# Expert weights in contiguous runs, and a last expert pass by halves, in a hybrid decoder trunk

## Chip, cores and metric

The kernel runs on one core of a Trainium2 chip. The metric is device time in microseconds (us) of one execution; a kernel is run several times and the median is given. One more execution is recorded by the hardware profiler, and all rows below come from that one.

## What is computed

Two layers of a decoder act on 512 tokens of 1024 features, all in float32. Layer 0 mixes with a state-space head group and a gated recurrence, layer 1 with latent attention. Behind each mixer stands the same mixture of experts, and it fills most of the time:

```python
N_GROUPS = 8
EXPERTS_PER_GROUP = 8
...
    g_sel = jnp.argmax(g_logits, axis=-1)
...
    top_vals, top_idx = lax.top_k(e_in_group, TOP_K)
    gates = p_g[:, None] * jax.nn.softmax(top_vals, axis=-1)
...
    def expert_block(args):
        xb, e = args
        return (jax.nn.silu(xb @ w1[e]) * (xb @ w3[e])) @ w2[e]
...
    out = jnp.zeros((n_tok, dm), h.dtype).at[tok_sorted].add(
        g_sorted[:, None].astype(h.dtype) * y_disp[dest])
```

Each expert has two up matrices, w1 and w3 (1024 x 256, 1 MB each), and one down matrix w2 (256 x 1024, 1 MB). All 64 experts of a layer are read, whatever the tokens chose: 192 MB a layer.

## The kernel before

**Passes.** A layer's experts are worked off in 18 passes (NP = 18, `ORDER`). The 128 rows of a pass are four strips of 32 token places, one expert each, or in four of the passes two strips of 64 places with two experts. Turns t = 0 to 63 count the strips in the order of the passes; turns 0 to 5 are fixed experts, and from turn 6 on a list made by the routing (`elist`) names the expert. In each pass (functions `te_rows`, `te_up`, `te_hidden`, `te_down`, `te_combine`) TensorE transposes the gathered token rows, makes the up products of all strips into one PSUM bank (L1687, 8 steps k of 128 features each, w1 and w3 side by side as 512 columns), transposes the gated hidden rows (L1696), makes the down products in two column halves nh of 512 (L1713), and adds the result to the tokens with eight products by a one-hot matrix `back` (the combine, L1724; in the last pass L1736). ScalarE and VectorE do what stands between: SiLU (L1777), gate product (L1813), copy of the hidden rows (L1819), copies of the down product's halves to `yo` (VectorE L1826 the first, ScalarE L1784 the second), `pick`, which makes `back` (L1592), and the additions to x (L1802, in the last pass L1841).

**Weight loads.** The SP queue issues all weight loads, in the order of the program, and stops where a slot is not free. There are seven slots for up weights (four `ring` tiles, `wbuf`, `extra`, `region_a`) and six for down weights. In the order of a pass: the up loads of its turns (L1877, each waits until the up products that used the slot are over), then its down loads (L1882). `up_weights_load` issues w1 and w3 as two DMAs of 1 MB; each of the 128 partitions reads one run of 8 KB of each, since feature p*8 + k goes to partition p. A down load is one DMA with 8 KB to a partition. Turns 6 to 63 are loaded while the passes run; the slots of turns 0 to 5 are filled beforehand.

**The last pass.** Its four turns are 60 to 63. Turns 62 and 63 use up slots that the pass before it sets free. Their down weights come in column halves (L1887, `down_half_load`), each a DMA of 512 KB with two runs of 2 KB to a partition, the four first halves and then the four second halves, with semaphores `s_wl[l][0]` and `s_wl[l][1]`. `te_up` waits for all four up loads, runs 32 products (64 instructions), and the down products wait for the first and then the second halves. `te_combine_last` follows when both down halves are issued. The last additions go by column halves. In layer 0 the next stage then transposes x (L241) and makes the attention's input projection (L938); in layer 1 the rows of x are stored.

**Gathers.** The GpSimd queue gathers the token rows of a pass (4 KB each, rows without a token left out) one pass ahead.

Of the kernel before, what the change touches and what calls it, by code (L numbers as in the profile page):

```python
# [96 lines left out]
def hybrid_decoder(nc, a, out):  # L97
    ctx = ExitStack()
    with ctx:
# [128 lines left out]
        def norm_transposes(n, c):  # L228
            TE.wait_ge(s_h, TC * RANK[n] + c + 1)
            hs = h[:, c, :].rearrange("p (q k) -> p k q", k=KC)  # L230
            for k in range(KC):
                last = TE.transpose(ps[:, nbank(n, c) + k // 4, (k % 4) * P:(k % 4 + 1) * P], hs[:, k, :], ident)
            last.then_inc(s_tr, 1)

        def raw_tensor():

            for c in range(TC):
                TE.wait_ge(s_ca, 8 * NP if c else 8 * NP - 2)
                xs = x[:, c, :].rearrange("p (q k) -> p k q", k=KC)
                for k in range(KC):  # L240
                    last = TE.transpose(ps[:, UBANK[2 * c + k // 4], (k % 4) * P:(k % 4 + 1) * P], xs[:, k, :], ident)  # L241
                last.then_inc(s_tr, 1)
# [1108 lines left out]
        w13 = [ring[b][:, 0:2, :] for b in range(RING)]  # L1351
        w13 += [v.rearrange("p (a n) -> p a n", a=2) for v in (wbuf[:, 0:4096], extra[:, :], rega[:, :])]
# [6 lines left out]
        UP_TURNS = [UP_SLOT.count(b) for b in range(7)]  # L1359
# [39 lines left out]
        s_w13 = [sem(f"s_w13{b}") for b in range(SLOTS + 1)]  # L1399
        s_hb = [sem(f"s_hb{l}") for l in range(2)]  # L1400
# [3 lines left out]
        def keep_clock(n):  # L1404

            for _ in range(n):
                TE.matmul(ps[:, 7, :], ident, tcount, start=True, stop=True)

        def route_tensor(l):
# [4 lines left out]
            TE.wait_ge(s_rw, 48 * l + 48)  # L1414
# [216 lines left out]
        def h_block(c, k):  # L1631
            return h[:, c, :].rearrange("p (q k) -> p k q", k=KC)[:, k, :]

        def xin_block(j, k):
            return xin[j].rearrange("p (q k) -> p k q", k=KC)[:, k, :]

        def up_weights(b, k):
            return w13[b].rearrange("p a (k f) -> p k a f", k=KC)[:, k, :, :]

        def hid_block(v, f):  # L1640
            return v.rearrange("p (q f) -> p f q", f=FC)[:, f, :]
# [57 lines left out]
        def te_down(n):  # L1699
# [7 lines left out]
            for nh in range(2):  # L1707
                if q == NP - 1:
                    TE.wait_ge(s_wl[l][nh], 64)
                for f in range(FC):  # L1710
                    at = f * D + nh * 512
                    for r, t in strip_slots(q):
                        last = TE.matmul(ps[r, 6 + nh, :], hidT[:, f, r], w2[t % SLOTS][:, at:at + 512],  # L1713
                                         start=f == 0, stop=f == FC - 1)
                last.then_inc(s_dn, 1)
# [13 lines left out]
        def te_combine_last(l):  # L1729

            n = NP * l + NP - 1
            TE.wait_ge(s_sel, n + 1)
            for nh in range(2):
                TE.wait_ge(s_yl[l][nh], 1)
                for c in range(TC):
                    TE.matmul(ps[:, LAST[4 * nh + c], :], back[:, c, :], yo[:, nh * 512:(nh + 1) * 512],  # L1736
                              start=True, stop=True).then_inc(s_cb, 1)

        def moe_tensor(l):
            te_rows(NP * l)  # L1740
            for q in range(NP):
# [14 lines left out]
                if q == NP - 1:  # L1756
                    te_combine_last(l)
# [46 lines left out]
        def moe_vector(l):  # L1804
# [38 lines left out]
            for q in range(NP):  # L1843
                n = NP * l + q
                gated(n)
# [12 lines left out]
                pick(n)  # L1858
# [415 lines left out]
```

## Time and profile before

| | us |
|---|---|
| median of 3 runs (1451.61 to 1454.38) | 1452.4 |
| span of the profiled execution | 1453.8 |
| layer 0 mixer and routing | 0 to 245 |
| layer 0 experts | 245 to 717 |
| layer 1 mixer and routing | 717 to 980 |
| layer 1 experts | 980 to 1449, then the store |

TensorE is PE, VectorE DVE, ScalarE ACT, GpSimd POOL; SPq is the queue of SP. In a table by stretch, PEclk is the granted TensorE clock as a share of 2.4 GHz (0.50 is 1.2 GHz), and the DMA share is the mean busy share of the core's 16 DMA engines (packets that overlap in the record can make it a little over 1). "issue" is time in which the profile shows no reason to wait. In the profile a float32 product counts as two instructions, so 32 products are x64.

### The profile page before, as it was taken

What the parts mean: (1) busy time and instruction counts of PE and PEld (TensorE: products, weight loads), DVE (VectorE), ACT (ScalarE), POOL (GpSimd) and SP (SyncE); (2) the same over time, 40 slices, a digit from 0 to 9 for tenths busy, and PEclk for the clock granted to TensorE, in tenths of its full rate; (3) what the DMA queues carried; (4) which work ended last, traced back from release to release, by engine and by line L of the source; (5) the groups of instructions that cost most, each with busy time, mean ns of one, the idle gap of its engine ahead of it and who ended that gap; (6) DMA issues with size and microseconds to landing.
All of it is one profiled execution on the core that took longest, in us unless ns stands there. A gap on an engine that the chain in (4) does not pass through costs nothing.

```text
span 1453.8 us, 16769 instructions
## 1 busy us (share of the span) xinstructions
PE 1217.5 (84%) x6400; PEld 560.4 (39%) x6400; DVE 606.9 (42%) x1195; ACT 255.8 (18%) x515; POOL 77.5 (5%) x79
## 2 busy tenths in 40 slices
PE   6989999795886886877899999998967877877895
PEld 5556445232332332332464566463322322322231
DVE  7999026452232232233216584254522332332242
ACT  5245112000000000000246653120000000000000
POOL 2013001100000000000000000000000000000000
PEclk9999999998898898899899999999988988988998
DMA  6100937999999999999600215359999999999995
GB/s 231 58 1 31 368 125 292 419 421 419 420 421 419 420 421 412 421 407 400 230 22 37 78 54 229 148 203 391 420 420 420 421 419 420 420 416 419 417 404 209
DMA packets 77732, 447.09 MB, mean 308 GB/s; under 512 B 10376, under 2 KB 12568, under 8 KB 29137
## 3 DMA queue, kind: packets, MB, share of 16 engines
q1 hardware_dynamic: 69536, 428.54, 72.2%
q0 software_dynamic: 6096, 11.09, 2.1%
q10 hardware_dynamic: 2016, 6.34, 1.1%
q8 instruction: 54, 0.88, 0.2%
q14 instruction: 30, 0.24, 0.0%
HBM read 449.49 MB, written 6.29 MB: 314 GB/s over the span
## 4 chain that ended last, share of the span: by engine, by line
PE 50%; DMA 36%; DVE 7%; SPq 4%; issue 2%; ACT 1%; DVEq 0%; POOLq 0%; ACTq 0%
DMA ring<-in_moe_w 21%; PE ps L1687 18%; DMA region_a<-in_moe_w 12%; PE ps L1046 4%; SPq L1877 3%; PE ps L1724 3%; PE ps L938 3%; PE ps L958 2%; PE ps L369 2%; PE ps L962 2%; PE ps L485 2%; PE ps L445 2%; PE ps L1713 2%; PE ps L1032 1%; DMA scr<-hrow,blkidx 1%
## 5 line engine op out<-in xcount | busy, mean ns | idle before, releaser
L1687 PE MATMUL ps<-ring,region_b 128*32 128x512 f32 (+1 forms) x1216 | 305.9, 685 | 92.5 <-DMA ring<-in_moe_w 55.4
L1724 PE MATMUL ps<-region_b 128*128 128x512 f32 x544 | 242.5, 599 | 2.8 <-ACT region_b L1784 2.8
L1687 PE MATMUL ps<-wbuf,region_b 128*32 128x512 f32 x288 | 163.6, 733 | 72.6 <-DMA ring<-in_moe_w 71.2
L1802 DVE TENSOR_TENSOR x<-ps,x 128x512 f32<-128x512 f32 x272 | 188.0, 691 | 55.1 <-PE ps L1724 51.8
L1813 DVE TENSOR_TENSOR scr<-scr,ps 128x256 f32<-128x256 f32 x36 | 15.2, 421 | 467.7 <-ACT scr L1777 467.7
L1687 PEld LDWEIGHTS ps<-ring,region_b 128*32 128x32 f32 (+1 forms) x1216 | 78.3, 129 | 242.7 <-issue 241.9
L1687 PE MATMUL ps<-extra,region_b 128*32 128x512 f32 x288 | 163.6, 733 | 0.0
L1724 PEld LDWEIGHTS ps<-region_b 128*128 128x128 f32 x544 | 100.6, 190 | 145.3 <-issue 138.8
L1687 PE MATMUL ps<-region_a,region_b 128*32 128x512 f32 x256 | 145.0, 731 | 0.0
L1713 PE MATMUL ps<-ring,scr 128*32 128x512 f32 (+1 forms) x704 | 123.6, 596 | 15.9 <-DVE scr L1819 12.7
L1777 ACT ACTIVATE scr<-ps 128x256 f32<-128x256 f32 x36 | 13.8, 383 | 478.0 <-PE ps L1687 478.0
L1687 PEld LDWEIGHTS ps<-wbuf,region_b 128*32 128x32 f32 x288 | 36.1, 131 | 138.9 <-issue 136.7
L1713 PE MATMUL ps<-wbuf,scr 128*32 128x512 f32 (+1 forms) x320 | 72.6, 596 | 7.1 <-DVE scr L1819 7.1
L1771 ACT ACTIVATE region_b<-ps 128x512 f32<-128x512 f32 x36 | 21.5, 597 | 241.5 <-PE ps L1672 241.5
L1826 DVE COPY region_b<-ps 128x512 f32<-128x512 f32 x36 | 24.9, 691 | 75.3 <-PE ps L1713 75.3
L369 PE MATMUL ps<-region_b,wbuf 128*128 128x512 f32 x128 | 55.8, 594 | 0.0
L1713 PEld LDWEIGHTS ps<-ring,scr 128*32 128x32 f32 (+1 forms) x704 | 31.3, 113 | 62.7 <-issue 44.2
L1784 ACT ACTIVATE region_b<-ps 128x512 f32<-128x512 f32 x36 | 21.5, 597 | 149.5 <-PE ps L1713 149.5
L493 DVE TENSOR_TENSOR x<-ps,x 128x512 f32<-128x512 f32 x16 | 11.0, 690 | 77.3 <-PE ps L485 44.5
L1652 POOL DMA_INDIRECT scr<-hrow,blkidx x18 | 18.1, 1005 | 413.4 <-PE ps L1672 328.2
L1687 PEld LDWEIGHTS ps<-extra,region_b 128*32 128x32 f32 x288 | 36.0, 131 | 0.0
L369 PEld LDWEIGHTS ps<-region_b,wbuf 128*128 128x128 f32 x128 | 24.1, 190 | 30.1 <-issue 29.9
(329 smaller groups left out, 1558.1 us busy)
## 6 DMA issues: line engine op xcount, KB each, us to landing
ring<-in_moe_w SPq DMA_DIRECT2D x232, 1024.0 KB, 22.5
wbuf<-in_moe_w SPq DMA_DIRECT2D x76, 1024.0 KB, 19.7
extra<-in_moe_w SPq DMA_DIRECT2D x36, 1024.0 KB, 22.4
region_a<-in_moe_w SPq DMA_DIRECT2D x32, 1024.0 KB, 25.0
ring<-in_moe_w SPq DMA_DIRECT2D x16, 512.0 KB, 13.1
wbuf<-in_ev_w_in SPq DMA_DIRECT2D x3, 2048.0 KB, 14.9
wbuf<-in_ev_w_out SPq DMA_DIRECT2D x2, 2048.0 KB, 14.9
hrow<-region_a ACTq DMA_DIRECT2D x8, 512.0 KB, 11.5
```

Of the source, the lines that this page charges most:

```text
L369: last = TE.matmul(ps[:, bank, :], w[:, k, m * P:(m + 1) * P], hT[:, k, :], start=k == 0, stop=k == KC - 1)
L445: TE.matmul(ps[:, 4 + (n + 2) % 4, :], gT[:, k, (n // 2) * P:(n // 2 + 1) * P], wout0[n % 2][:, MT + k, :], start=k == 0, stop=False)
L485: last = TE.matmul(ps[:, 4 + (n + 2) % 4, :], ya[:, k, (n // 2) * P:(n // 2 + 1) * P], wout0[n % 2][:, k, :], start=False, stop=k == MT - 1)
L938: last = TE.matmul(ps[:, UBANK[2 * c + n], 0:HW], hT[:, k, c * P:(c + 1) * P], win[n][:, k, :], start=k == 0, stop=k == KC - 1)
L958: last = TE.matmul(bank, cT[:, k, cc], wuq[:, k, n * 512:(n + 1) * 512], start=k == 0, stop=k == 2)
L962: last = TE.matmul(bank, cT[:, 3 + k, cc], wukv[:, k, n * 512:(n + 1) * 512], start=k == 0, stop=k == 1)
L1046: last = TE.matmul(ps[:, n, :], oT[:, k, (n // 2) * P:(n // 2 + 1) * P], wout[n % 2][:, k, :], start=k == 0, stop=k == KC - 1)
L1687: last = TE.matmul(ps[r, 2, :], xtr[:, k, r], up_weights(UP_SLOT[t], k), start=k == 0, stop=k == KC - 1)
L1713: last = TE.matmul(ps[r, 6 + nh, :], hidT[:, f, r], w2[t % SLOTS][:, at:at + 512], start=f == 0, stop=f == FC - 1)
L1724: TE.matmul(ps[:, SUMS[i % 4], :], back[:, i // 2, :], yo[:, (i % 2) * 512:(i % 2 + 1) * 512], start=True, stop=True).then_inc(s_cb, 1)
L1802: V.tensor_tensor(xs, ps[:, SUMS[i % 4], :], xs, ALU.add).then_inc(s_ca, 1)
L1877: nc.sync.dma_start(w13[b][:, n, :], src).then_inc(s, 16)
```

## The change

Four things change.

1. The host lays the weights out as the tiles hold them. w1 and w3 of one expert become one array `p_w13` with 16 KB in a row to a partition, ordered by k, and feature k*128 + p goes to partition p. An up load is then one DMA of 2 MB. `p_w2` is ordered by column half. The mixers' weights, the router's and one gain vector are laid out likewise; their runs had been 1.4 to 8 KB long. The transposes read contiguous columns instead of every eighth; the number of products is the same.
2. The up weights of turns 62 and 63 (`HALVED`) come as two halves over the features: both first halves (k 0 to 3), then both second halves, with own semaphores `s_uh`.
3. In the last pass the up products wait for the first halves before k = 0 and for the second halves before k = 4. Four products without use (`keep_clock`, into PSUM bank 0) run before the first wait.
4. `te_last` puts the first three combine products of column half 0 between the two down halves, and `pick` moves ahead of the gate product in VectorE's order.

```diff
-            for n, name in enumerate(("moe_w1", "moe_w3")):
-                src = a[name][w][bass.ds(e, 1), :, :].rearrange("a (p k) f -> p (a k f)", k=KC)
-                nc.sync.dma_start(w13[b][:, n, :], src).then_inc(s, 16)
+            src = a["p_w13"][w][bass.ds(e, 1), :, :].rearrange("a p n -> (a p) n")
+            nc.sync.dma_start(w13[b], src).then_inc(s, 16)
...
+        def up_half_load(b, w, e, kh, s):
+
+            src = a["p_w13"][w][bass.ds(e, 1), :, kh * 2048:(kh + 1) * 2048].rearrange("a p n -> (a p) n")
+            nc.sync.dma_start(w13[b][:, kh * 2048:(kh + 1) * 2048], src).then_inc(s, 16)
...
-            src = a["moe_w2"][w][bass.ds(e, 1), :, nh * 512:(nh + 1) * 512].rearrange("a (p k) f -> p (a k) f", k=FC)
+            src = a["p_w2"][w][bass.ds(e, 1), :, nh * D:(nh + 1) * D].rearrange("a p n -> (a p) n")
...
-                    up_weights_load(UP_SLOT[t], l, e, s_w13[UP_SLOT[t]])
+                    if t not in HALVED:
+                        up_weights_load(UP_SLOT[t], l, e, s_w13[UP_SLOT[t]])
+                        continue
+                    if t == HALVED[1]:
+                        for kh in range(2):
+                            for t_, e_ in todo[2:]:
+                                up_half_load(UP_SLOT[t_], l, e_, kh, s_uh[l][kh])
...
-                TE.wait_ge(s_w13[UP_SLOT[t]], 32 * up_turn(l, t))
+                if t not in HALVED:
+                    TE.wait_ge(s_w13[UP_SLOT[t]], 16 * up_turn(l, t))
+            if q == NP - 1:
+                keep_clock(4, 0)
...
+                if q == NP - 1 and k % 4 == 0:
+                    TE.wait_ge(s_uh[l][k // 4], 32)
...
-        def te_combine_last(l):
+        def te_last(l):
...
+            TE.wait_ge(s_wl[l][0], 64)
+            down_half(NP - 1, 0)
             TE.wait_ge(s_sel, n + 1)
...
+            TE.wait_ge(s_yl[l][0], 1)
+            for c in range(TC - 1):
+                combine(0, c)
+            TE.wait_ge(s_wl[l][1], 64)
+            down_half(NP - 1, 1)
+            combine(0, TC - 1)
+            TE.wait_ge(s_yl[l][1], 1)
+            for c in range(TC):
+                combine(1, c)
...
                 n = NP * l + q
+                if q == NP - 1:
+                    pick(n)
                 gated(n)
...
-            wv = a["ev_w_in"].rearrange("(p k) n -> p k n", k=KC)
-            sp.dma_start(wcol[0], wv[:, :, 0:512]).then_inc(s_ev_x[0], 16)
+            sp.dma_start(wbuf[:, 0:4096], a["p_ev_w_in"][0]).then_inc(s_ev_x[0], 16)
```

On TensorE at the end of the last pass of layer 1, before, both down halves (L1713) stand ahead of the eight combine products (L1736); the semaphores end in the layer and the half:

```order
L1696 MATMUL ps<-con,scr 128x128 [waits s_hte,s_ac]
L1713 MATMUL ps<-ring,scr 32x512 [waits s_wl10,s_ca,s_hte]
L1713 MATMUL ps<-ring,scr 32x512 x7
L1713 MATMUL ps<-ring,scr 32x512 [waits s_wl11]
L1713 MATMUL ps<-ring,scr 32x512 x7
L1736 MATMUL ps<-region_b 128x512 [waits s_yl10,s_sel]
L1736 MATMUL ps<-region_b 128x512 x3
L1736 MATMUL ps<-region_b 128x512 [waits s_yl11]
L1736 MATMUL ps<-region_b 128x512 x3
```

The same place in the changed kernel, where L1722 is the down product and L1743 the combine:

```order
L1702 MATMUL ps<-con,scr 128x128 [waits s_hte,s_ac]
L1722 MATMUL ps<-ring,scr 32x512 [waits s_wl10,s_ca,s_hte]
L1722 MATMUL ps<-ring,scr 32x512 x7
L1743 MATMUL ps<-region_b 128x512 [waits s_yl10,s_sel]
L1743 MATMUL ps<-region_b 128x512 x2
L1722 MATMUL ps<-ring,scr 32x512 [waits s_wl11]
L1722 MATMUL ps<-ring,scr 32x512 x7
L1743 MATMUL ps<-region_b 128x512
L1743 MATMUL ps<-region_b 128x512 [waits s_yl11]
L1743 MATMUL ps<-region_b 128x512 x3
```

Three combine products now stand between the down halves, and the first of them waits for the copy of the first half (`s_yl10`) while the second down half stands behind it.

On SP's queue, the loads of the last pass in layer 1, before (128x2048 is 1 MB, 128x2x512 is 512 KB; ISA is SP's address arithmetic):

```order
L1877 DMA wbuf<-in_moe_w 128x2048 x2
L1877 ISA [waits s_up]
L1877 DMA extra<-in_moe_w 128x2048 x2
L1877 ISA [waits s_up]
L1877 DMA ring<-in_moe_w 128x2048 x2
L1877 ISA [waits s_up]
L1877 DMA ring<-in_moe_w 128x2048 x2
L1887 DMA ring<-in_moe_w 128x2x512 [waits s_dn] x2
```

The same loads in the changed kernel, where L1899 is the whole up load, L1909 the half one and L1914 the half down load:

```order
L1899 DMA wbuf<-in_p_w 128x4096
L1899 ISA [waits s_up]
L1899 DMA extra<-in_p_w 128x4096
L1909 ISA [waits s_up]
L1909 DMA ring<-in_p_w 128x2048
L1909 ISA
L1909 DMA ring<-in_p_w 128x2048
L1914 ISA [waits s_dn]
L1914 DMA ring<-in_p_w 128x1024
```

The loads keep their order by turn; the last two turns are now four DMAs of 1 MB with 8 KB runs, first halves first, and the down halves have one run of 4 KB to a partition.

## Rows read from the trace of the kernel before

**Rows 1.** Page, span in 40 slices: DMA busy tenths, and GB/s moved.
```profile
DMA  6100937999999999999600215359999999999995
GB/s 231 58 1 31 368 125 292 419 421 419 420 421 419 420 421 412 421 407 400 230 22 37 78 54 229 148 203 391 420 420 420 421 419 420 420 416 419 417 404 209
```

**Rows 2.** Page, chain that ended last, shares by line.
```profile
DMA ring<-in_moe_w 21%; PE ps L1687 18%; DMA region_a<-in_moe_w 12%; PE ps L1046 4%; SPq L1877 3%; PE ps L1724 3%; PE ps L938 3%; PE ps L958 2%; PE ps L369 2%; PE ps L962 2%; PE ps L485 2%; PE ps L445 2%; PE ps L1713 2%; PE ps L1032 1%; DMA scr<-hrow,blkidx 1%
```

**Rows 3.** Chain in order of time, layer 0's last pass: start, us, what.
```profile
672.79 21.30 DMA ring<-in_moe_w
...
694.41 9.97 PE ps L1687 x64
...
706.31 3.64 PE ps L1713 x32
709.95 7.06 PE ps L1736 x16
717.01 3.69 PE ps L241 x32
```

**Rows 4.** The same chain at layer 1's end.
```profile
1397.52 7.10 PE ps L1687 x64
...
1406.20 20.87 DMA ring<-in_moe_w
...
1427.31 8.75 PE ps L1687 x64
...
1438.00 3.64 PE ps L1713 x32
1441.64 7.08 PE ps L1736 x16
```

**Rows 5.** Stretches: us, busy PE, PEld, DVE, ACT, POOL; PEclk, DMA share, GB/s.
```profile
155.00:160.00 5.00, 5.00 (x13) 2.17 (x12) 1.33 (x2) 0.69 (x1) 0.00 (x0) 1.00 1.05 403
...
165.00:170.00 5.00, 5.00 (x13) 2.18 (x12) 0.00 (x0) 0.00 (x0) 0.00 (x0) 1.00 1.02 426
170.00:175.00 5.00, 5.00 (x13) 2.19 (x12) 0.00 (x0) 0.00 (x0) 0.00 (x0) 1.00 1.02 423
...
1427.30:1430.70 3.40, 3.39 (x17) 0.90 (x21) 0.00 (x0) 0.00 (x0) 0.00 (x0) 0.51 1.00 369
...
671.00:680.00 9.00, 6.49 (x49) 3.09 (x46) 2.59 (x5) 1.58 (x3) 0.00 (x0) 1.00 0.99 394
...
1430.00:1436.00 6.00, 6.00 (x56) 1.56 (x48) 0.00 (x0) 0.00 (x0) 0.00 (x0) 0.94 0.45 173
1436.00:1440.00 4.00, 2.53 (x25) 0.99 (x26) 0.85 (x3) 0.38 (x1) 0.00 (x0) 1.00 0.02 7
```

**Rows 6.** DMA queues, 300 to 660 us: packets, MB, share of 16 engines.
```profile
q1 hardware_dynamic: 20182, 146.97, 98.6%
...
q8 instruction: 12, 0.20, 0.2%
```

**Rows 7.** The same, 1428 to 1431 us (2 KB runs).
```profile
q1 hardware_dynamic: 574, 1.11, 99.6%
```

**Rows 8.** Instructions in time order; brackets: idle before, and its releaser.
```profile
674.44 0.62 PE L1713 MATMUL ps<-ring,scr 128*32 128x512 f32 x2 [1.81 <-DMA wbuf<-in_moe_w]
...
678.79 7.13 PE L1724 MATMUL ps<-region_b 128*128 128x512 f32 x16 [0.71 <-ACT region_b L1784]
...
1411.81 7.13 PE L1724 MATMUL ps<-region_b 128*128 128x512 f32 x16 [0.71 <-ACT region_b L1784]
```

**Rows 9.** VectorE's copy of a first down half, one pass earlier.
```profile
1409.44 0.69 DVE L1826 COPY region_b<-ps 128x512 f32<-128x512 f32 x1 [2.95 <-PE ps L1713]
```

**Rows 10.** SP's queue in time order, layer 0's first passes.
```profile
252.27 3.97 SPq L1877 DMA_DIRECT2D ring<-in_moe_w  x6
```

**Rows 11.** Chain in order of time, the kernel's start and first gather.
```profile
3.86 15.71 DMA con<-in_p_const
...
255.29 9.34 DMA scr<-hrow,blkidx
```

More of the change, by code:

```diff
@@ L229, in norm_transposes @@
             TE.wait_ge(s_h, TC * RANK[n] + c + 1)
[L230 removed]
             for k in range(KC):
[L232 removed]
+                last = TE.transpose(ps[:, nbank(n, c) + k // 4, (k % 4) * P:(k % 4 + 1) * P], h_block(c, k), ident)
             last.then_inc(s_tr, 1)
@@ L1349, in hybrid_decoder @@
         xyo = regb[0:XR, 3072:4096]
-        w13 = [ring[b][:, 0:2, :] for b in range(RING)]
-        w13 += [v.rearrange("p (a n) -> p a n", a=2) for v in (wbuf[:, 0:4096], extra[:, :], rega[:, :])]
+        w13 = [ring[b][:, 0:2, :].rearrange("p a n -> p (a n)") for b in range(RING)]
+        w13 += [wbuf[:, 0:4096], extra[:, :], rega[:, :]]
         w2 = [ring[b][:, 2, :] for b in range(RING)] + [wbuf[:, 4096:6144], wbuf[:, 6144:8192]]
@@ L1358, in hybrid_decoder @@
         UP_SLOT = [t % 7 if t < UP_LAST else (t - UP_LAST) % 6 for t in range(NE)]
-        UP_TURNS = [UP_SLOT.count(b) for b in range(7)]
+        HALVED = (NE - 2, NE - 1)
+        UP_TURNS = [UP_SLOT[:NE - 2].count(b) for b in range(7)]
         def turn(l, t):
@@ L1399, in hybrid_decoder @@
         s_w13 = [sem(f"s_w13{b}") for b in range(SLOTS + 1)]
+        s_uh = [[sem(f"s_uh{l}{kh}") for kh in range(2)] for l in range(2)]
         s_hb = [sem(f"s_hb{l}") for l in range(2)]
@@ L1402, in hybrid_decoder, with keep_clock @@
         s_gate, s_gate4 = sem("s_gate"), sem("s_gate4")
-        def keep_clock(n):
+        def keep_clock(n, bank=7):
             for _ in range(n):
-                TE.matmul(ps[:, 7, :], ident, tcount, start=True, stop=True)
+                TE.matmul(ps[:, bank, :], ident, tcount, start=True, stop=True)
         def route_tensor(l):
@@ L1707, in te_down, with down_half @@
             for nh in range(2):
[L1708 to L1715, printed above, removed]
+                if q < NP - 1:
+                    down_half(q, nh)
+        def down_half(q, nh):
+            for f in range(FC):
+                at = (nh * FC + f) * 512
+                for r, t in strip_slots(q):
+                    last = TE.matmul(ps[r, 6 + nh, :], hidT[:, f, r], w2[t % SLOTS][:, at:at + 512],
+                                     start=f == 0, stop=f == FC - 1)
+            last.then_inc(s_dn, 1)
         def te_combine(n):
@@ L1727, in hybrid_decoder, with combine @@
         LAST = (3, 4, 0, 1, 2, 5, 6, 7)
-        def te_combine_last(l):
+        def te_last(l):
             n = NP * l + NP - 1
-            TE.wait_ge(s_sel, n + 1)
[L1733 to L1737, printed above, removed]
+            def combine(nh, c):
+                TE.matmul(ps[:, LAST[4 * nh + c], :], back[:, c, :], yo[:, nh * 512:(nh + 1) * 512],
+                          start=True, stop=True).then_inc(s_cb, 1)
+            TE.wait_ge(s_wl[l][0], 64)
+            down_half(NP - 1, 0)
+            TE.wait_ge(s_sel, n + 1)
+            TE.wait_ge(s_yl[l][0], 1)
[7 more added lines that the diff above has]
+                combine(1, c)
         def moe_tensor(l):
@@ L1857, in moe_vector @@
                     rows(n + 1)
-                pick(n)
+                if q < NP - 1:
+                    pick(n)
                 if q == 0:
@@ L2236, in channels, with columns @@
         return v.reshape(MT, P).T
+    def columns(w, n):
+        k = w.shape[0] // P
+        return w.reshape(k, P, n, -1).transpose(2, 1, 0, 3).reshape(n, P, -1)
     ldt = np.broadcast_to(g["s5_log_dt"][0][:, None], (32, 64))
```

66 lines of the change are left out of this document (32 added, 34 removed).

## Prediction

> **What bounds the kernel now.** I read the slices first: in both expert stages the DMA engines are busy throughout at 416 to 421 GB/s, apart from the edges, and nowhere else for long [rows 1]. The chain of waits says the same from the other end: a third of the span is expert weights on their way, and the up products (L1687) that wait for them are the next item [rows 2]. So two things can move the time: what the DMA engines need for 192 MB a layer, and what is left to do when the last weights are in. The two tails stand in the chain in order of time. Layer 1: the last up weights land at 1406.20 + 20.87 = 1427.1, up products until 1436.1, hidden rows 1.9, both down halves 3.64, combine until 1448.7 [rows 4]. Layer 0 likewise from 694.1 to 717.0, with 9.97 us for the up products [rows 3]. These 32 products take 7.10 us when TensorE comes to them straight from other work [rows 4]; in the tail they begin at a granted clock of 0.51, the level of 1.2 GHz, since TensorE stood still for 8.4 us before [rows 4, 5, 8].
>
> One more reading is needed. When the up weights have landed at 1427.1, 4.2 MB of down halves are still to be seen at the end of the queue, but after 1427.3 only 369 GB/s x 3.4 us + 173 x 6 = 2.3 MB move, and the DMA share falls from 1.00 to 0.45 [rows 5]. So the 16 engines don't end together: a load has landed when its slowest engine has its part, and the slowest engine sets the tail.
>
> **Longer runs.** What does a packet cost beside its bytes? Two answers from rows. By packet times: from 300 to 660 us 16 engines x 360 us x 98.6% = 5679 us for 20182 packets and 146.97 MB [rows 6], from 1428 to 1431 47.8 us for 574 packets and 1.11 MB [rows 7]; the two equations give 11.6 ns a packet and 37.0 ps a byte. By throughput: 2 KB runs move at about 403 GB/s (16 x 2048 B / 403 = 81.3 ns), 8 KB runs at 423 to 426 (308.8 ns) [rows 5]; that gives 5.5 ns a packet and 37.0 ps a byte. Packets overlap a little (shares above 1), so I take 5.5, since landing goes by throughput; 11.6 is one end, 0 the other, if 16 KB still move as two packets or the fixed part hides behind the bytes. An up load is per engine 16 packets of 8 KB and 2 short ones that end the DMAs, and becomes 8 and 1: 9 x 5.5 = 50 ns less. It counts from turn 7 on, where the stream begins that then never rests (252.27 [rows 10]), to turn 61: 55 loads, 2.7 us a layer. Turns 62 and 63 keep 8 KB runs. The eight half down loads go from 16 packets to 8: 64 x 5.5 = 0.35 us. Together 3.05 us a layer on every engine, **6.1 us** in both; 13.0 with 11.6 ns, 0 with 0.
>
> Above 512 B the Trainium skill (DMA: Bandwidth & Descriptors, section Specifications) holds a transfer to be at line rate. By that, runs of 8 KB could gain nothing from 16 KB, the 6.1 us would be 0 and the time that of the first rival below. The rows at 403 and 424 GB/s [rows 5] speak against it, by 5%.
>
> **Other loads.** Shorter runs also go from the mixers' weights. These stages are chains of TensorE and VectorE (DMA 0 to 3 tenths [rows 1]), so I count them at nothing, but for the constants at the start: they land at 3.86 + 15.71 = 19.6, on the chain [rows 11], behind x and 2 MB of projection weights. Those are 64 packets of 2 KB per engine and become 8 of 16 KB: 56 x 5.5 = 0.3 us; I take 0.2, as other queues run beside it. The one DMA in place of two spares SP an issue, and SP gains address arithmetic; its queue is far ahead (loads land some 20 us after issue [rows 4]). Contiguous columns for the transposes: nothing, the work is hidden in TensorE's pauses before each pass. A gathered row waits behind one 16 KB packet instead of an 8 KB one, 8 rows per engine x 0.31 = 2.5 us more on the 9.3 us of the first gather [rows 11]; it is prefetched in later passes, and the stream of loads goes on meanwhile, so nothing.
>
> **The last pass.** Layer 1, with today's landing times. TensorE is free at 1411.81 + 7.13 = 1418.9 [rows 8]. Four products without use at 7.08 / 8 = 0.89 us each [rows 4] end at 1422.5. First halves: 2 MB, 16 packets of 309 ns on the slowest engine, land 4.9 us before the second, at 1422.1. Half of the up products at the fast clock, 7.10 / 2 = 3.55 [rows 4], end at 1426.0. A pause of 1.2 us follows, then the second half from 1427.3 to 1430.9. A pause of 1.81 us left the clock at 1.00 [rows 5, 8], so I expect no fall. Up products are thus 5.2 us earlier. Hidden rows + 1.9 = 1432.8; the first down halves, another 4.9 + 0.2 us of packets behind the up weights, are in at 1432.2. Down half 1.8, to 1434.6. Here the new order costs: the combine now waits for the copy of the first half, 0.2 + 0.69 [rows 9], which the second down half used to cover; behind it in TensorE's queue stand three combine products and the second down half. Combine from 1435.5, three products 2.65, to 1438.2; second down halves have landed at about 1437.3 (share 0.02 after 1436 [rows 5]); 1.8 to 1440.0; five combine products 4.4, during the first of which ScalarE copies the second half: 1444.4 against 1448.7, **4.3 us**. The moved `pick` lies in VectorE's idle time; at its old place it would stand behind the copy and delay the first combine.
>
> Layer 0: TensorE is free at 678.79 + 7.13 = 685.9 [rows 8], the useless products end at 689.5, first halves land at 689.2, half of the products end at 693.0, the other half goes from 694.4 to 698.0 (704.4 before), hidden rows to 699.9, then 1.8 + 0.9 + 2.65 + 1.8 + 4.4: 711.5 against 717.0 [rows 3], **5.5 us**. What comes next, L241 and the projection L938, follows at once: its weights, 2.9 MB behind the down halves (704.3), take 6.9 us at 420 GB/s and are there at 711.2, before L938 at 715.2.
>
> Sum: 6.1 + 0.2 + 4.3 + 5.5 = 16.1 us. The profiled execution's span of 1453.8 would be 1437.7; it lies 1.4 above the median, and I take the same difference off the median: 1452.4 - 16.1 = **1436.3**. The tails move with the weights' landing, so the parts add up.
>
> **Rivals.** (1) The change does not do what it says for the stream: 16 KB still move as two packets of 8 KB, or the fixed part is hidden. For: no data packet above 8 KB is seen on the weight queue. Against: 403 versus 424 GB/s. Only the tails stay: 1452.4 - 9.8 = 1442.6. (2) The whole packet time counts, 11.6 ns: 13.0 + 0.4 + 9.8 off, 1429.2. (3) The clock falls after all, in the pause between the halves or because the useless products end too early: the up products then take as long as now, 8.75 - 7.10 and 9.97 - 7.10 more [rows 3, 4], 1436.3 + 4.5 = 1440.8. Against it: the pauses are under 1.5 us. (4) Slower: long packets run worse than two short ones. The only packets of 16 KB in the trace, those of the instruction queue, take 0.2% of 5760 us / 12 = 0.96 us each [rows 6], against 0.62 for two of 8 KB. If that held for 2 x 55 x 8 packets on an engine, they would cost 0.34 x 880 = 300 us: 1452.4 - 9.8 + 300 = 1743. It decides from 18 ns a packet on (16 us / 880), that is from 636 ns. Against: those are single packets into another memory that share an engine with the weights, and from 2 KB to 8 KB the rows only gain.
>
> For row pitches from 512 KiB on, the Trainium skill (DMA: Bandwidth & Descriptors, section Latency and other measured facts) reports slower copies. The new pitch is 16 KB, and no run here shows such a loss.
>
> **How the numbers follow.** Forecast 0.52, rival 1 0.20, rival 2 0.13, rival 3 0.08, rival 4 0.04; 0.03 is left for a loss that eats the gain. The range takes in the first four, 1429 to 1443, and leaves out rival 4, the rest and the edges. A measurement of this kernel tells some 0.2% (2.9 us) from no change; every case but rival 4 and the rest is further on the fast side: faster 0.93, same 0.03, slower 0.04.
>
> **What would show it.** Right: the profile after has up loads of 2 MB, some 28000 fewer packets on the weights' queue (62 x 2 experts x 160, and 8400 of the mixers' short runs), and a slightly higher GB/s in the stream; the last up products of both layers in two groups of 3.5 us at PEclk 1.00 with about 1 us between them; the chain's tail shorter by 4.3 and 5.5 us; the last up weights of a layer landing 2.7 us earlier after its stream began. Wrong: packets as many as before with GB/s unchanged (rival 1); PEclk near 0.5 in the last pass (rival 3); a lower GB/s in the stream (rival 4); TensorE waiting before the second down half for its weights.

## The result

The changed kernel takes 1444.47 us (median of 4 runs, 1444.38 to 1444.98), the kernel before 1453.39 us in the runs beside it (4 runs, 1451.61 to 1456.1). The ratio is 0.9937, with a 95% interval from 0.9925 to 0.9949. So the change gains 8.9 us where 16.1 were forecast, and the time lies 1.5 us above the range. The profiled execution has a span of 1442.6 us, against 1453.8 before.

I cut both spans at the same places: the first load of turn 6 on SP's queue, the landing of the layer's last up weights (the second halves in the changed kernel), and the end of the last combine product. "Stream" is the first stretch, "tail" the second. The changes are taken before rounding.

| span in us | before | after | change | forecast |
|---|---|---|---|---|
| start to layer 0's stream | 246.7 | 245.9 | -0.8 | -0.2 |
| layer 0 stream | 447.4 | 442.6 | -4.7 | -3.05 |
| layer 0 tail | 22.9 | 24.2 | +1.2 | -5.5 |
| between the layers | 264.3 | 264.7 | +0.4 | 0 |
| layer 1 stream | 445.7 | 442.4 | -3.3 | -3.05 |
| layer 1 tail | 21.6 | 17.7 | -4.0 | -4.3 |
| rest | 5.1 | 5.1 | 0 | 0 |
| span | 1453.8 | 1442.6 | -11.2 | -16.1 |

One line of this table is far off, and it is more than the whole miss of the span: layer 0's tail, which was to be 5.5 us shorter and is not shorter at all. (It was 22.7 and 22.5 in two kernels below with the same last pass, so no loss of 1.2 is to be read from it either.) The streams gained more than forecast.

The page of the changed kernel, slices of DMA (compare [rows 1]), and of its queues the weight queue q1 and the instruction queue q8 (packets, MB, share of 16 engines):

```profile
DMA  5100927999999999999501114458999999999996
GB/s 232 58 1 31 378 116 288 418 425 423 424 425 423 425 425 416 427 422 406 221 9 50 63 69 194 185 204 350 426 425 423 425 425 424 424 420 421 424 396 255
...
q1 hardware_dynamic: 41184, 428.53, 71.4%
...
q8 instruction: 54, 0.88, 0.3%
```

In the expert stages mostly 423 to 427 GB/s now stand where mostly 419 to 421 stood. The weight queue has 41184 packets, 28352 fewer than the 69536 of the page of before; some 28000 were expected.

The chain of layer 1's end (start, us, what), to be held against [rows 4]:

```profile
1399.31 20.47 DMA ring<-in_p_w
...
1419.91 3.67 PE ps L1693 x32
...
1425.45 1.97 PE ps L1722 x16
1427.45 0.70 DVE region_b L1846
...
1428.29 2.81 PE ps L1743 x6
1431.10 1.85 PE ps L1722 x16
1432.95 4.50 PE ps L1743 x10
```

This is the forecast, step by step: behind the landing only half of the up products is left (3.67 us), the first down half, the copy that the combine now waits for, three combine products, the second down half without a wait for weights, five combine products. The clock did not fall. By stretches (busy PE, PEld, DVE, ACT, POOL; PEclk, DMA share, GB/s) the useless products, the first and the second half of the up products:

```profile
1411.50:1415.10 3.60, 3.60 (x13) 1.37 (x13) 1.31 (x3) 0.00 (x0) 0.00 (x0) 1.00 1.01 409
1415.10:1418.70 3.60, 3.60 (x33) 0.90 (x32) 0.00 (x0) 0.00 (x0) 0.00 (x0) 1.00 1.02 411
1419.90:1423.60 3.70, 3.64 (x32) 1.10 (x32) 0.00 (x0) 0.00 (x0) 0.00 (x0) 1.00 0.65 261
```

Layer 0 has the same instructions and another story. Its chain, beside [rows 3]:

```profile
674.88 7.13 PE ps L1733 x16
682.02 4.39 issue
686.41 5.37 PE ps L1408 x8
691.78 7.05 PE ps L1693 x64
...
700.69 1.97 PE ps L1722 x16
...
703.52 2.81 PE ps L1743 x6
706.34 1.85 PE ps L1722 x16
708.19 4.49 PE ps L1743 x10
712.68 3.62 PE ps L239 x32
```

The combine of pass 16 (L1733) ends at 682.02, as the forecast's step has it. Then come 4.39 us of "issue", in which TensorE waits for nothing that the profile shows. The useless products (L1408) start only at 686.41, on a clock that then falls, and take 5.37 us in place of 3.6: the granted clock is 0.68 on the mean of their stretch, between the two levels of 0.50 and 1.00 (columns as above).

```profile
682.00:686.30 4.30, 0.02 (x1) 0.00 (x0) 1.24 (x2) 0.00 (x0) 0.00 (x0) 1.00 1.02 413
686.40:691.80 5.40, 5.39 (x12) 2.10 (x16) 0.00 (x0) 0.00 (x0) 0.00 (x0) 0.68 1.03 414
```

When they end, at 691.78, all up weights have been in for three microseconds (688.5), and the up products run in one piece of 7.05 us.

The 4.39 us have a name. Between pass 16 and pass 17 each engine's program holds a block that treats tokens beyond an expert's places. It stands behind a test (`with eng.If(0 < nov)`, L1944 before and L1977 now) that is never met with these inputs, so the engine jumps over it. The instructions of that line, in the changed kernel (duration in ns, least/median/most of the two layers, and the two starts):

```profile
L1977 ACTq COMPARE_BRANCH  x2: 45/48/50, 675.0 to 1404.5; - x2
L1977 PEldq COMPARE_BRANCH  x2: 428/3226/6023, 680.2 to 1409.7; - x2
L1977 DVEq COMPARE_BRANCH  x2: 56/64/72, 683.0 to 1412.4; - x2
```

and on TensorE in the kernel before:

```profile
L1944 PEldq COMPARE_BRANCH  x2: 1332/3730/6127, 684.1 to 1417.0; - x2
```

TensorE's jump takes 6.02 us in layer 0 and 0.43 us in layer 1. Before, it took 6.13 us in layer 0 too, from 684.1 to 690.3, and nobody saw it: the weights came at 694.1. It stood in no row that the forecast read.

### The profile page after: what moved, and what is told of

It reads as the page before. It is cut to its first block, busy times and chain, and to the rows that moved or that the text cites. A ratio compares the mean times of both kernels' runs of the same rounds, so it can differ in the third digit from the quotient of the medians.

```text
span 1442.6 us, 16685 instructions
## 1 busy us (share of the span) xinstructions
PE 1219.1 (85%) x6416; PEld 556.7 (39%) x6416; DVE 606.9 (42%) x1195; ACT 255.8 (18%) x515; POOL 75.1 (5%) x77
## 3 DMA queue, kind: packets, MB, share of 16 engines
q1 hardware_dynamic: 41184, 428.53, 71.4%
## 4 chain that ended last, share of the span: by engine, by line
PE 51%; DMA 37%; DVE 7%; issue 2%; ACT 1%; SPq 1%; DVEq 0%; POOLq 0%; ACTq 0%
DMA ring<-in_p_w 19%; PE ps L1693 17%; DMA region_a<-in_p_w 15%; PE ps L1733 4%; PE ps L1045 4%; PE ps L937 3%; PE ps L1722 2%; PE ps L957 2%; PE ps L368 2%; PE ps L961 2%; PE ps L484 2%; PE ps L444 2%; DMA scr<-hrow,blkidx 2%; PE ps L1031 1%; DMA wbuf<-in_p_w 1%
## 5 line engine op out<-in xcount | busy, mean ns | idle before, releaser
L1693 PE MATMUL ps<-ring,region_b 128*32 128x512 f32 (+1 forms) x1216 | 297.7, 666 | 83.6 <-DMA ring<-in_p_w 49.3
L1733 PE MATMUL ps<-region_b 128*128 128x512 f32 x544 | 242.6, 599 | 2.8 <-ACT region_b L1804 2.8
L1693 PE MATMUL ps<-wbuf,region_b 128*32 128x512 f32 x288 | 158.2, 712 | 58.2 <-DMA ring<-in_p_w 56.8
L1693 PE MATMUL ps<-extra,region_b 128*32 128x512 f32 x288 | 158.2, 712 | 0.0
L1733 PEld LDWEIGHTS ps<-region_b 128*128 128x128 f32 x544 | 100.5, 190 | 145.3 <-issue 138.8
L1722 PE MATMUL ps<-ring,scr 128*32 128x512 f32 (+1 forms) x704 | 125.7, 601 | 16.4 <-DVE scr L1839 13.2
L1722 PE MATMUL ps<-wbuf,scr 128*32 128x512 f32 (+1 forms) x320 | 74.3, 607 | 7.4 <-DVE scr L1839 7.4
L1722 PEld LDWEIGHTS ps<-ring,scr 128*32 128x32 f32 (+1 forms) x704 | 31.5, 114 | 65.9 <-issue 45.9
## 6 DMA issues: line engine op xcount, KB each, us to landing
ring<-in_p_w SPq DMA_DIRECT2D x88, 1024.0 KB, 22.7
extra<-in_p_w SPq DMA_DIRECT2D x18, 2048.0 KB, 24.3
```

The costliest lines, as they stand in the source:

```text
L1693: last = TE.matmul(ps[r, 2, :], xtr[:, k, r], up_weights(UP_SLOT[t], k), start=k == 0, stop=k == KC - 1)
L1733: TE.matmul(ps[:, SUMS[i % 4], :], back[:, i // 2, :], yo[:, (i % 2) * 512:(i % 2 + 1) * 512], start=True, stop=True).then_inc(s_cb, 1)
```

## Experiments

**Theories.** Theory B, as the expectations call it: the jump over the overflow block holds TensorE and costs layer 0's tail what was forecast as gain. Its rival, S: something else in the new last pass does it (the half loads, the useless products or the new order). For the streams: the longer packets speed them up, or the order of the weights in memory does. The first kernels take the change apart, and all are measured by the cuts of the table above. Stream and tail in us, the length of TensorE's jump, the median time, and its ratio to runs of the kernel before made beside it (medians of 1452.99 to 1454.79):

| kernel | stream 0, 1 | tail 0, 1 | jump 0, 1 | median | ratio to before (95%) |
|---|---|---|---|---|---|
| before | 447.4, 445.7 | 22.9, 21.6 | 6.13, 1.33 | 1453.39 | |
| after | 442.6, 442.4 | 24.2, 17.7 | 6.02, 0.43 | 1444.47 | 0.9937 (0.9925 to 0.9949) |
| layout | 442.7, 442.3 | 22.2, 21.6 | 6.17, 0.98 | 1445.02 | 0.9938 (0.9925 to 0.9952) |
| lastpass | 447.6, 446.2 | 22.3, 17.7 | 6.15, 0.43 | 1451.14 | 0.9987 (0.9978 to 0.9996) |
| split8k | 446.5, 446.3 | 22.5, 17.7 | 6.14, 0.43 | 1447.47 | 0.9956 (0.9942 to 0.997) |
| no_branch | 442.7, 441.4 | 17.7, 17.7 | none | 1435.16 | 0.9867 (0.9851 to 0.9883) |
| no_warm | 442.9, 442.5 | 22.1, 17.8 | 6.17, 0.60 | 1440.82 | 0.9914 (0.9899 to 0.9928) |
| plain_tail | 442.7, 442.3 | 22.9, 20.6 | 5.95, 0.43 | 1443.87 | 0.9932 (0.9918 to 0.9946) |
| pad128 | 442.9, 442.6 | 22.7, 17.7 | 6.19, 0.43 | 1442.45 | 0.9917 (0.9902 to 0.9932) |
| best | 442.8, 443.4 | 19.0, 23.2 | 6.03, 6.01 | 1443.39 | 0.9917 (0.99 to 0.9934) |
| fill32 | 442.6, 442.5 | 17.7, 17.7 | 0.45, 0.42 | 1437.05 | 0.9886 (0.9866 to 0.9906) |
| fill128 | 442.5, 442.4 | 17.8, 17.7 | 0.45, 0.33 | 1436.02 | 0.9882 (0.9861 to 0.9904) |
| fill192 | 442.6, 442.4 | 17.7, 22.7 | 0.36, 0.32 | 1442.82 | 0.9924 (0.9903 to 0.9945) |
| fill144_no_warm | 442.9, 442.5 | 17.8, 17.8 | 0.36, 0.32 | 1437.52 | 0.9884 (0.9866 to 0.9902) |

The parts of the span that these kernels do not set out to change differ from one execution to the next: the start ends at 243.8 to 246.9, and the stretch between the layers takes 263.2 to 264.7. So stage figures tell more than the medians where it is about one or two microseconds. The edits are shown against the changed kernel, in part.

### layout: the new layout alone

The changed kernel with the last pass as it was: whole up loads, no useless products, down, down, combine.

```diff
-        HALVED = (NE - 2, NE - 1)
+        HALVED = ()
...
-            for c in range(TC - 1):
+            for nh in range(2):
+                TE.wait_ge(s_wl[l][nh], 64)
+                down_half(NP - 1, nh)
+            for c in range(TC):
...
```

> The new weight layout alone: loads of 2 MB with 16 KB runs and down halves with 4 KB runs, the last pass as in the kernel before. Theory B (a branch over the overflow code holds TensorE's queue in layer 0's last pass, so halves and useless products gain nothing there): the stream of loads is as early as in the changed kernel (last up weights of layer 0 at about 688.5 us, 694.1 before), and the tails from there to the last combine are those of before, 22.9 us in layer 0 and 21.7 in layer 1; span about 1442.6 - 1.2 + 4.0 = 1445.4. Rival S (the half loads or the new order delay layer 0's tail, TensorE is not held): the stream gain is the same, and layer 0's tail is shorter than in the changed kernel by the whole 5.5 us that were missed, span 1441.

Both streams are as short as in the changed kernel, the tails are close to those expected, and the time is the same within its scatter. So the layout makes nearly the whole gain that was measured, and the new last pass, as it came, nearly none: it takes 3.9 us off the tail of layer 1 (21.6 to 17.7) and nothing off that of layer 0 (22.2 here, 22.5 to 24.2 with the new last pass).

### lastpass: the new last pass alone

The loads and layout of before with halves, useless products, new order and the moved `pick`.

```diff
-                TE.wait_ge(s_w13[UP_SLOT[t]], 16 * up_turn(l, t))
+                TE.wait_ge(s_w13[UP_SLOT[t]], 32 * up_turn(l, t))
...
-                at = (nh * FC + f) * 512
+                at = f * D + nh * 512
...
```

> The new last pass alone on the old layout (half up loads in runs of 4 KB, half down loads in runs of 2 KB). Theory B: layer 0: TensorE is held until 690.3, the useless products take 5.4 us at the low clock to 695.8, after the second halves (694.1); the last combine ends at most 0.5 us earlier than before (717.0). Layer 1: 4.0 us earlier. Span 1453.8 - 4.3 = 1449.5. Rival S: layer 0 is as late as in the changed kernel relative to its weights for another reason, and no gap without reason stands before the useless products.

The streams are those of before (447.6 and 446.2). Layer 1's tail has its gain, layer 0's is only 0.6 shorter than before, near the 0.5 at most that theory B expected. The miss therefore hangs on the last pass in layer 0, not on the layout.

### split8k: the packet's size by itself

The changed kernel, but each up load as two DMAs of 1 MB with 8 KB runs, from the same array.

```diff
-            nc.sync.dma_start(w13[b], src).then_inc(s, 16)
+            for i in range(2):
+                nc.sync.dma_start(w13[b][:, i * 2048:(i + 1) * 2048], src[:, i * 2048:(i + 1) * 2048]).then_inc(s, 16)
...
```

> The changed kernel with each up load issued as two DMAs of 1 MB with 8 KB runs, same layout in memory and in the tile. If the stream's gain (4.7 us in layer 0, 3.3 in layer 1) is the fixed cost of a packet, it goes: last up weights of layer 0 at about 693 in place of 688.5; layer 0's tail hides most of that (TensorE is held there anyway), layer 1 loses 3.3 us: span 1446. The first gather falls back from 10.8 us to 9.3. If the gain is of the layout (one contiguous run of 2 MB per expert), the stream is as in the changed kernel: 1442.6.

The streams are 3.8 and 3.9 us longer, and nearly the whole gain of the streams is gone. The order of the weights in memory is the same, so it is not what speeds them up. The time rises by only 3.0 us, since layer 0's tail came out 1.6 shorter in this execution, and the start and the stretch between the layers 1.5 each. The weight queue from 300 to 660 us (packets, MB, share of 16 engines), of the changed kernel and then of split8k; [rows 6] has before:

```profile
q1 hardware_dynamic: 13741, 148.78, 98.2%
```

```profile
q1 hardware_dynamic: 20221, 147.23, 98.5%
```

With long runs 1.55 MB more get through in 6480 packets fewer, in a stretch in which the queue is full both times. The price of a packet follows from the streams: 3.8 us for 55 loads x 9 packets on each engine = 495 packets, 7.7 ns each. It lies between the 5.5 that I took and the 11.6 of the second rival. Of the 9 packets 8 are the halved runs and one is the short packet that ends the second DMA; this run does not tell their prices apart.

### no_branch: the jump taken away

The changed kernel without the overflow block in TensorE's program; the block is left out, and these inputs never enter it.

```diff
-                if q == NP - 2:
-                    extra_tensor(l, overflow(TE, l))
```

> The changed kernel without TensorE's part of the overflow handling (left out: a block that is entered only where an expert has more tokens than places; with these inputs no engine enters it). Theory B: the stall of 4.4 us before the useless products in layer 0 goes, they run at the fast clock from the end of the combine (682.0) to 685.6, the up products follow in two halves and end at 692.2 in place of 698.8; layer 0 ends 6 to 6.5 us earlier, layer 1 as in the changed kernel: span 1436.3. Rival S (the queue waits there for something else): no change.

Layer 0's tail falls from 24.2 to 17.7 us and is now that of layer 1; the time is 1435.16, 1.1 from the forecast. That it comes so near is in part luck: beside it the kernel before took 1454.46, so 19.3 us are gained and not 16.1. The chain at layer 0's end:

```profile
667.57 20.56 DMA ring<-in_p_w
688.13 0.14 issue
688.26 3.67 PE ps L1693 x32
...
701.31 4.49 PE ps L1743 x10
705.80 3.62 PE ps L239 x32
```

The 3.67 us behind the landing are the second half of the up products, as they were forecast. The useless products start when the combine ends and take 3.60 us, the pause between the two halves is 1.20 us, and the granted clock stays at 1.00. That settles theory B: with the jump out of the way, every step of the forecast's last pass holds, and the tail is 17.7 where the forecast's steps make 711.5 - 694.1 = 17.4.

### no_warm and plain_tail: are the useless products or the order to blame?

no_warm is the changed kernel without the four useless products:

```diff
-            if q == NP - 1:
-                keep_clock(4, 0)
```

> The changed kernel without the four useless products. Theory B: in layer 0 the up products begin when the branch is over, at 686.4 in place of 691.8, at the low clock at first, take 8.7 to 10 us and end at 695 to 696.4 in place of 698.8: 2.4 to 3.7 us earlier. In layer 1, where TensorE comes straight from the combine, it then stands still for 3 us before the first halves and may fall to the low clock: 0 to 2 us later. Span 1440 to 1442. Rival S: no gain in layer 0.

plain_tail keeps them, with the old order behind the up products:

```diff
-            TE.wait_ge(s_wl[l][0], 64)
-            down_half(NP - 1, 0)
+            for nh in range(2):
+                TE.wait_ge(s_wl[l][nh], 64)
+                down_half(NP - 1, nh)
...
```

> The changed kernel with both down halves ahead of the combine, as before. In layer 0 all down halves have landed (698.5) before the up products end (698.8), so the new order only costs there: 1.2 us earlier with the old one. In layer 1 the second down half then waits for its weights (1429.7) and the combine behind it: 1.2 us later. Span unchanged within 0.5. If the new order were what delays layer 0 (rival S): 3 us earlier or more.

In layer 0 both do a little harm, since behind the long jump there is no time left to fill. The landing is a poor mark there, as TensorE comes from the jump: the tail is 24.2, 22.7 and 22.5 in the changed kernel, pad128 and split8k, whose last pass is the same. From the end of the jump to the last combine these three take 26.4 us each, no_warm 24.3 and plain_tail 25.1. So the useless products cost 2.1 there and the new order 1.3, and neither explains the missing 6.7. In layer 1 the new order is worth 2.9 us (20.6 against 17.7), more than the 1.2 expected: with the old order TensorE stood still for 2.34 us before the second down half, and that half then took 3.57 us at a granted clock of 0.52, where it takes 1.85 in the changed kernel:

```profile
1422.02 1.92 PE L1722 MATMUL ps<-ring,scr 128*32 128x512 f32 x16 [0.52 <-DVE scr L1837]
1426.28 3.57 PE L1722 MATMUL ps<-ring,scr 128*32 128x512 f32 x16 [2.34 <-DMA ring<-in_p_w]
```

These two lines (instructions in time order; in brackets the idle time before and who ended it) are of plain_tail. The three combine products that the change puts there fill the pause.

### pad128 and best: what makes the jump long?

The jump is the same instruction in both layers, and takes 6.0 us in one and 0.43 in the other. The instruction queue q8 moves 54 packets of 16 KB, and 51 in no_branch, where only TensorE's program is shorter, so I take them to be TensorE's: one for about 245 of its 13200 or so instructions. In layer 0 one comes in the middle of the jump. A first try to move the jump against these packets put 128 no-operations at the start of TensorE's program:

```diff
+            for _ in range(128):
+                t.nop()
```

> The changed kernel with 128 empty instructions at the start of TensorE's program, where it waits for x. Theory B with the cause that the branch's target has to be fetched from memory behind the weights (packets of the instruction queue follow the branch in layer 0, one precedes it in layer 1): moving all of TensorE's program can turn the stall on or off in either layer; if off in layer 0, 6 us earlier (span 1436.5), if on in layer 1, up to 4 us later there. If the branch costs the same wherever it stands: no change, 1442.6.

None of them is in the trace, and the number of TensorE's instructions before the jump is the same as ever. The run says nothing on the place. As far as the trace shows it is the changed kernel over again, at 1442.45 us instead of 1444.47, and so a measure of the scatter.

best was to be the better kernel: useless products and new order only in layer 1, where they help.

```diff
-            if q == NP - 1:
+            if l and q == NP - 1:
                 keep_clock(4, 0)
...
```

> The changed kernel with the useless products in layer 1 alone and the old order of down and combine in layer 0. Theory B: layer 0's up products begin at 686.4 at the low clock and end at about 695.2 (698.8 in the changed kernel), the down halves follow at 697 and 698.8, the last combine ends at 707.9 in place of 712.7: 4.7 us earlier, span 1437.9, and layer 1 unchanged. Rival S: 1.2 us earlier at most.

The expectation missed, a span of 1441.5 for 1437.9: the kernel gained in layer 0 and lost as much in layer 1, where the jump now takes 6.01 us; the line of the jump on TensorE in best:

```profile
L1989 PEldq COMPARE_BRANCH  x2: 6012/6022/6033, 677.5 to 1402.7; - x2
```

Sixteen instructions fewer in layer 0 had turned a short jump of layer 1, some 6360 instructions later, into a long one. The kernels no_warm, layout and before have as many recorded instructions ahead of that jump as best, and there it takes 0.6 to 1.3 us: as I read it, they stand on the edge, so the count alone does not settle it. (The six runs of best lie between 1438.27 and 1445.12, so the jump may have been short in some; only one was traced.) With the start of the 16 KB packet of the instruction queue that is nearest to the jump:

| kernel, layer | jump starts | packet starts | TensorE goes on | after the packet |
|---|---|---|---|---|
| best, 1 | 1402.7 | 1406.3 | 1408.7 | 2.5 |
| before, 0 | 684.1 | 687.8 | 690.3 | 2.5 |
| after, 0 | 680.2 | 683.7 | 686.2 | 2.5 |
| before, 1 | 1417.0 | 1415.9 | 1418.3 | 2.4 |
| layout, 1 | 1407.3 | 1405.9 | 1408.3 | 2.4 |
| no_warm, 1 | 1407.8 | 1406.1 | 1408.4 | 2.4 |
| after, 1 | 1409.7 | 1407.4 | 1410.1 | 2.7 |

Where the packet comes late, TensorE goes on 2.4 to 2.5 us after the packet's start, whenever the jump began; where it came over 2 us before, the jump is short. The other seven kernels with a long jump in layer 0 show the same there. The packet of the changed kernel's layer 0 in the transfers from 683.4 to 684.0 us:

```profile
q8 instruction: 1, 0.02, 11.1%
```

### fill32, fill128, fill192: the jump moved

If that is so, a few instructions more ahead of the jump of layer 0 bring the packet in before it. The changed kernel with tiny products without use in layer 0's passes 5 to 8, where TensorE waits for weights anyway (2, 8 or 12 in each pass):

```diff
+            if l == 0 and q in (5, 6, 7, 8):
+                for _ in range(2):
+                    TE.matmul(ps[0:16, 0, 0:16], ident[:, 0:16], ident[:, 0:16], start=True, stop=True)
```

> The changed kernel with 8 tiny products (16 columns) without use, 32 instructions of TensorE, put into its idle time in passes 5 to 8 of layer 0. Place theory: TensorE's instructions come in packets of 16 KB, one for about 256 instructions; the jump over the overflow block is long where the next packet was not called before the jump. In layer 0 the jump is TensorE's instruction 6589, and without the block the next packet came at 6673, 84 later. 32 more instructions are too few: the jump in layer 0 stays near 6.0 us, layer 0's tail (landing of the last up weights to the last combine) near 24 us, that of layer 1 at 17.6 (its jump stays at 0.43), time 1443 to 1445. Rival, that the length belongs to this jump wherever it stands (the first one of the program, say): the same.

> The same with 32 tiny products, 128 instructions. Place theory: the jump of layer 0 is now instruction 6717, 44 behind the place at which the packet came without the block; it takes 0.4 to 1.4 us, TensorE is at its useless products 4.5 to 5.5 us earlier, layer 0's tail is 17.7 to 19 us and the time about 1437 to 1439, below that of the changed kernel by 5 to 6; layer 1's jump moves by as many instructions as the packets and stays near 0.43, tail 17.6. Rival: the jump stays at 6.0 us, tail 24, time 1444.

> The same with 48 tiny products, 192 instructions. Place theory: the jump stands 108 instructions behind the packet, so it is at its shortest, 0.43 us in layer 0 and in layer 1; tail of layer 0 17.7, of layer 1 17.6, time about 1437 to 1438. Rival: 6.0 us in layer 0, tail 24, time 1444.

The first expectation missed: 32 instructions were enough (28 more by the trace, where four waits are gone). The jump of fill32, and its chain at layer 0's end:

```profile
L1980 PEldq COMPARE_BRANCH  x2: 416/434/451, 677.2 to 1401.9; - x2
```

```profile
687.11 0.14 issue
687.24 3.67 PE ps L1696 x32
...
700.28 4.49 PE ps L1746 x10
704.77 3.62 PE ps L239 x32
```

The packet now starts at 674.4, 2.8 us ahead of the jump, and layer 0's tail is 17.7. fill128 came out as expected. At 1437.05 and 1436.02 us these two, which compute all that the changed kernel does, are faster than both kernels. They have the time that was forecast, though from a kernel before of 1454.79 beside them. The estimate that 84 instructions were needed took the packet's place in no_branch, where it may have come later than it was called for.

fill192 missed in layer 1: both jumps are short, and the tail is 22.7. TensorE's instructions there (as above):

```profile
1401.84 2.74 PE L1736 MATMUL ps<-region_b 128*128 128x512 f32 x6
1404.41 0.59 PE L1408 MATMUL ps<-con 128*128 128x512 f32 x1
1409.51 4.86 PE L1408 MATMUL ps<-con 128*128 128x512 f32 x7 [4.50 <-issue]
```

One useless product runs, then TensorE stands still for 4.50 us; the packet starts at 1407.0, and it goes on 2.5 us later. So the stall had not gone. It had moved past the jump, as I read it to the place where the code at hand ended. No jump waits there, and the cost is much the same: 5.0 us of tail. Of the three expectations of the place theory two missed; it has the kind of cause right, but does not yet tell the place.

### fill144_no_warm: the useless products once more

fill128 with 36 tiny products and without the four useless ones of the last pass.

```diff
-            if q == NP - 1:
-                keep_clock(4, 0)
...
-                for _ in range(8):
+                for _ in range(9):
```

> The changed kernel with 36 tiny products (144 instructions of TensorE) in layer 0's passes 5 to 8, and without the four useless products of the last pass. Both jumps stay short (0.3 to 0.5 us). Theory that the useless products pay for themselves once the jump is short: the up products of the last pass start cold, at about 0.5 of the clock, at the landing of the first halves or earlier; their two groups then take 4.3 to 5 us each in place of 3.6, the tails are 18 to 19.5 us against 17.7 of the kernel with 128 instructions, and the time is 1 to 3 us above its 1436.0. Rival, that they are worth nothing: both tails 17.7, time 1436.0 within the scatter of 1.5 us, because the first group has time until the second halves land.

My theory fell. Tails of 17.8 and 17.8 us and 1437.52 us (1435.1 to 1438.39) are those of fill128 (1435.4 to 1438.51): with the jump short the useless products are worth nothing here. The stretch of the first up products in layer 0 and in layer 1:

```profile
683.00:687.00 4.00, 3.17 (x32) 0.90 (x24) 0.00 (x0) 0.00 (x0) 0.00 (x0) 1.00 1.01 411
...
1407.00:1411.00 4.00, 3.64 (x32) 1.13 (x32) 0.00 (x0) 0.00 (x0) 0.00 (x0) 1.00 1.01 400
```

The clock stayed at 1.00 over pauses of 2.6 and 3.2 us.

## Why the forecast failed, and what of it held

**The step that failed** is "TensorE is free at 678.79 + 7.13 = 685.9 [rows 8], the useless products end at 689.5". The first number is the end of the combine in [rows 8], and it was right for the combine. It was not the time at which TensorE could start something new, because the jump of L1944 ended at 690.3. I had read the pause before the up products as a wait for weights, since their landing ended it [rows 3]. A pause that ends with a landing shows only that the landing came last; what else lay in it comes to light when the landing moves forward. With it fell the sentence that the tails move with the weights' landing: in layer 0 the last pass moved with the end of the jump. Instead of 5.5 us gained, layer 0's tail lost 1.2 in the profiled execution, a miss of 6.7; the span's miss is 4.9, since the streams gave 2.0 more. no_branch and fill32 show the cause: without the jump, or with a short one, the tail is 17.7, and 22.9 - 17.7 = 5.2 us of gain are there.

The Trainium skill (Runtime: NRT & Kernel Launch, section Instruction fetch mechanics) says that instructions are fetched ahead in sequence, in blocks of 16 KiB, and that a taken branch to code that is not at hand waits for a fetch. The traces agree: where the packet came only after the jump had begun, the jump took 5.9 to 6.2 us on TensorE, of which 3.4 to 3.8 pass before the packet starts.

The line of the jump in the trace of before, 1.33 and 6.13 us, would have given a rival. With TensorE free at 690.3 and not 685.9, the forecast's own steps put the useless products' end at 693.9, that of the up products at 701.0 and the last combine at 714.5: 2.5 us of gain in place of 5.5, and a time of about 1439 by this estimate. The clock, which fell behind the jump, makes the useless products 1.8 us longer still.

**Longer runs**: right in kind, the price too small. 5.5 ns a packet was taken, 7.7 measured by split8k; 3.05 us a layer forecast, 4.7 and 3.3 measured between before and after. Reading the price from throughput rather than from packet times was the better choice. The rule of the Trainium skill by which transfers from 512 B on run at line rate (DMA: Bandwidth & Descriptors, section Specifications) does not hold between 8 and 16 KB here, by 0.9%: 3.8 us a layer. Rivals 1 and 4 are out, and the price of rival 2, 11.6 ns, is too high.

**Layer 1's tail**: 4.0 measured for 4.3. The pause of 1.2 us between the halves, the clock, the copy of 0.70 us that the combine now waits for, the second down half without a wait: all as forecast. That the new order costs the copy was right; that it also fills a pause of 2.34 us, behind which the granted clock was 0.52, was not counted, and it is what makes it worth 2.9 us.

**Rival 3**, the clock, gave 1440.8 for a fall in both layers. In layer 0 the clock did fall, not behind a pause between halves but behind that of the jump.

**The base.** I took span and time to differ by 1.4 us. A run's time is its span plus 1.8 us; the profiled execution of before (1453.8) thus stands for a run of 1455.6, above most of its kernel's runs (medians of 1453.0 to 1454.8 in the comparisons), while the profiled one of after (1442.6) stands for 1444.4, its median. So of the 11.2 us between the spans 8.9 are left between the medians.

**Nothing** was expected of the gathers and the middle, and nothing came. The first gather takes 10.80 us instead of 9.34 [rows 11], and 8.51 in split8k with its 8 KB runs. TensorE waits for it, in both layers together 3.9 us longer than before, but the weights run on meanwhile (DMA share 0.99 to 1.03 from 256 to 326 us), and the streams show no loss.

## What to carry to other kernels

Before a stage is moved forward, list what else lies in the pause that it shortens, instructions that the page does not count as busy included: branches above all, by the line of the test. Code that is not run is not free: a jump over a long block cost 6 us here when, by the times of the packets, the instructions behind it were not yet at hand, and whether they were hung on some 30 instructions many passes earlier; so a kernel that is tuned to a few microseconds should be looked at again for this after each edit. Large loads in a few long runs paid even from 8 to 16 KB.

## What was not expected of the hardware

- The start of a 16 KB instruction packet to TensorE's going on: 2.35 to 2.51 us in fourteen places, at 13 jumps (the table's rows but the last, and layer 0 of seven more kernels) and at the stall of fill192 that stands at no jump. From the jump's start to the packet's 3.4 to 3.8 us, in the ten long jumps. Which instructions a packet holds, and when it is called for, the profile does not show.
- ScalarE and VectorE jump over blocks of the same `if` in 45 to 72 ns.
- The same pause can leave the clock high or not: before the up products of layer 1 TensorE stood still for 3.2 us in fill144_no_warm and for 3.19 in no_warm. In the first PEclk stayed at 1.00; in the second it was 0.61 in the second microsecond of the products, which took 8.80 us in all. Why is open.
